# A second copy made by block transposition in a recurrence, and values as weights in window attention

## What was changed

In the recurrence, `x[:, 0]` is no longer computed by products and a subtraction: VectorE transposes `x[:, 1]` in blocks of 32x32. Up to the level before the last, the inverse is made of diagonal blocks of at most 32x32, so that this is its transpose. In the window attention the values are the weights and the turned probabilities the moving data, two heads side by side in the two halves of the array's columns; the result comes out turned. The reciprocal of each query's sum is spread over the 64 rows of a head by a product with the identity, copied out and multiplied in. The order of the attention's channels changes with it, and the load of the branch weights follows it.

```diff
# window_attention
                     pe.wait_ge(copied_a, u + 1)
                     pe.wait_ge(copied_v, u + 1)
-                    if n:
-                        pe.wait_ge(y_copied, n)
+                    pe.wait_ge(inv_done, u + 1)
+                    if u >= 2:
+                        pe.wait_ge(o_done, u - 1)
                     for j in heads:
-                        tiles = keys(n, j)
-                        first = 0 if j == 0 else 10 - len(tiles)
-                        for k, t in enumerate(tiles):
-                            mm = nc.tensor.matmul(pO[:, u % 2, j * HD:(j + 1) * HD], probT[:, u % 2, first + k],
-                                                  v[:, t, j * HD:(j + 1) * HD], start=(k == 0), stop=(k == len(tiles) - 1))
+                        nc.tensor.matmul(pO[j * HD:(j + 1) * HD, u % 2, P:2 * P],
+                                         inv[:, u % 2, j:j + 1].to_broadcast([P, HD]), ident, start=True, stop=True,
+                                         tile_position=(0, j * HD))
+                    tiles = [keys(n, j) for j in heads]
+                    count = len(tiles[0])
+                    for k in range(count):
+                        for j in heads:
+                            mm = nc.tensor.matmul(pO[j * HD:(j + 1) * HD, u % 2, 0:P],
+                                                  v[:, tiles[j][k], j * HD:(j + 1) * HD],
+                                                  probT[:, u % 2, k if j == 0 else 10 - count + k], start=(k == 0),
+                                                  stop=(k == count - 1), tile_position=(0, j * HD))
                     mm.then_inc(pv_done, 1)
-                def turn_out(n):
-                    pe.wait_ge(o_done, 4 * n + 4)
-                    for t in range(4):
-                        tr = nc.tensor.transpose(pY[:, t // 2, t % 2], out[:, n % 2, t * P:(t + 1) * P], ident)
-                    tr.then_inc(turned_out, 1)
...
+                def invert(u):
+                    p = u % 2
+                    dve.wait_ge(rested, u + 1)
+                    if u >= 2:
+                        dve.wait_ge(pv_done, u - 1)
+                    chain(nc.vector.tensor_tensor(inv[:, p], total[:, u % 4], rest[:, u % 4], ALU.add))
+                    nc.vector.reciprocal(inv[:, p], inv[:, p]).then_inc(inv_done, 1)
                 def outputs(u):
                     n, m = STEPS[u]
-                    p = u % 2
-                    dve.wait_ge(rested, u + 1)
-                    chain(nc.vector.tensor_tensor(inv[:, p], total[:, u % 4], rest[:, u % 4], ALU.add))
-                    chain(nc.vector.reciprocal(inv[:, p], inv[:, p]))
                     dve.wait_ge(pv_done, u + 1)
-                    nc.vector.tensor_tensor(
-                        out[:, n % 2].rearrange("p (j m i) -> p j m i", j=2, i=HD)[:, :, m],
-                        pO[:, p, 0:2 * HD].rearrange("p (j i) -> p j i", i=HD),
-                        inv[:, p].unsqueeze(2).to_broadcast([P, 2, HD]), ALU.mult).then_inc(o_done, 1)
-                def copy_out(n):
-                    dve.wait_ge(turned_out, n + 1)
-                    for b in range(2):
-                        ins = nc.vector.tensor_copy(yT[:, 2 * b:2 * b + 2, n * P:(n + 1) * P], pY[:, b])
-                    ins.then_inc(y_copied, 1)
+                    if u >= 2:
+                        dve.wait_ge(o_done, u - 1)
+                    chain(nc.vector.tensor_copy(spread[:, u % 2], pO[:, u % 2, P:2 * P]))
+                    nc.vector.tensor_tensor(yT[:, m, n * P:(n + 1) * P], pO[:, u % 2, 0:P], spread[:, u % 2], ALU.mult
+                                            ).then_inc(o_done, 1)
                 for u in range(len(STEPS)):
+                    invert(u)
                     copy(u)
                     if u:
                         outputs(u - 1)
-                    if u and u % 4 == 0:
-                        copy_out(u // 4 - 1)
                     if u + 2 < len(STEPS):
                         maxima(u + 2)
# recurrence, TensorE
-                        pe.wait_ge(pool_done[d], PO.at(i, "lv", 0))
-                        pe.sem_inc(passed, 1)
-                        done(d, turned(d, 3, lambda sl, m, cp: b["lv"][:, 0, sl]))
...
-                            if lv < LEVELS - 1:
-                                products(d, 1, every, (of(b["x"][:, 1]), of(b["t"])))
                             done(d, products(d, 2, every, (of(b["t"]), of(b["x"][:, 1]))))
# recurrence, VectorE
+                def turn_blocks(b):
+                    x = b["x"].rearrange("p q s i -> p q (s i)")
+                    return nc.vector.transpose(x[:, 0], x[:, 1])
...
-                        nc.vector.scalar_tensor_tensor(b["x"][:, 1], b["lv"][:, 0], -1.0, eyes, ALU.mult, ALU.add)
-                        dve.wait_ge(pe_done[d], PE.at(i, "m0"))
-                        nc.vector.scalar_tensor_tensor(b["x"][:, 0], tiles(banks[d][:, 3]), -1.0, eyes,
-                                                       ALU.mult, ALU.add).then_inc(dve_done[d], 1)
+                        chains[d](nc.vector.scalar_tensor_tensor(b["x"][:, 1], b["lv"][:, 0], -1.0, eyes, ALU.mult,
+                                                                 ALU.add))
+                        turn_blocks(b).then_inc(dve_done[d], 1)
                     for lv in range(1, LEVELS):
                         for d in dirs:
                             b = w[d]
                             dve.wait_ge(pe_done[d], PE.at(i, "x", lv))
-                            q = 0 if lv < LEVELS - 1 else 1
-                            own = b["x"][:, q:2].rearrange("p q s i -> p q (s i)")
-                            nc.vector.tensor_tensor(own, own, banks[d][:, 1 + q:3], ALU.subtract
-                                                    ).then_inc(dve_done[d], 1)
+                            own = b["x"][:, 1].rearrange("p s i -> p (s i)")
+                            last = nc.vector.tensor_tensor(own, own, banks[d][:, 2], ALU.subtract)
+                            if lv < LEVELS - 1:
+                                chains[d](last)
+                                last = turn_blocks(b)
+                            last.then_inc(dve_done[d], 1)
# merge of the branches
+def load_branch(eng, w, mats, m, loaded):
+    by_heads = mats[0].rearrange("(j m i) c -> j i m c", j=2, i=HD)
+    for j in range(2):
+        eng.dma_start(w[64 * j:64 * j + 64, 0], by_heads[j][:, :, m * P:(m + 1) * P]).then_inc(loaded, 16)
+    eng.dma_start(w[:, 1], by_tiles(mats[1])[:, :, m * P:(m + 1) * P]).then_inc(loaded, 16)
```

More of the change, by code:

```diff
@@ L1039, in window_attention @@
         rest, total = (s.sb(x, [P, 4, 2]) for x in ("rest", "total"))
-        out = s.sb("out", [P, 2, H * HD])
+        spread = s.sb("spread", [P, 2, P])
         pS, pO = s.ps("pS", [P, 2, 3 * 512]), s.ps("pO", [P, 2, 512])
-        pY = pO[:, :, P:3 * P].rearrange("p b (t i) -> p b t i", i=P)
         loaded, ready, s_full, max_done, sums = (s.sem("loaded"), s.sem("ready"), s.sem("s_full"), s.sem("max"),
@@ L1047, in window_attention @@
         side_done = s.sem("side")
-        o_done, turned_out, y_copied, chain_sem = s.sem("o"), s.sem("turned_out"), s.sem("y_copied"), s.sem("chain")
+        o_done, inv_done, chain_sem = s.sem("o"), s.sem("inv_done"), s.sem("chain")
         with nc.Block() as block:
@@ L1123, in _ @@
                         scores(u + 2)
-                    if u and u % 4 == 0:
-                        turn_out(u // 4 - 1)
                 weigh(len(STEPS) - 1)
-                turn_out(NB - 1)
             @block.scalar
@@ L1225, in _ @@
                 outputs(len(STEPS) - 1)
-                copy_out(NB - 1)
 def prepare_recurrence(nc, name, cst, ident, rkv, lora_a, lora_b, k_k, gate_g2, kk, lora_in, g_dram):
@@ L1389, in recurrence @@
     dirs = (0, 1)
-    PE = Order([("gb",), ("gk",), ("tb",), ("tv",), ("m0",)] + [(x, lv) for lv in range(1, LEVELS) for x in "tx"] +
+    PE = Order([("gb",), ("gk",), ("tb",), ("tv",)] + [(x, lv) for lv in range(1, LEVELS) for x in "tx"] +
                [(x, c) for c in cs for x in ("rhs", "u", "y", "s")], [("y", c) for c in cs], CT)
@@ L1393, in recurrence @@
                [(x, c) for c in cs for x in ("rhs", "u")])
-    DV = Order([("gb",), ("gk",), ("m0",)] + [("x", lv) for lv in range(1, LEVELS)] +
+    DV = Order([("gb",), ("gk",)] + [("x", lv) for lv in range(LEVELS)] +
                [(x, c) for c in cs for x in ("y", "s")], [("y", c) for c in cs], CT)
@@ L1515, in turn @@
                             pe.wait_ge(pool_done[d], PO.at(i, "lv", lv))
-                            pe.wait_ge(dve_done[d], DV.at(i, "m0") if lv == 1 else DV.at(i, "x", lv - 1))
+                            pe.wait_ge(dve_done[d], DV.at(i, "x", lv - 1))
                             if lv == 1:
@@ L1653, in turn @@
                 def turn(i, final):
-                    chains = [Chain(dve, dve_chain[d], i, 3) for d in dirs]
```

(16 more changed lines are left out.)

## The computation

```python
def latent_window_attention(q, k, v, kc, vc, sink):          # 8 query heads on 2 key heads, HEAD_DIM 64
    s_loc = einsum('bnqgrd,bnkgd->bngrqk', qb, kb) * scale   # 128 queries by 3 x 128 keys around them
    s_ctx = einsum('bnqgrd,bcgd->bngrqc', qb, kc) * scale    # 256 context keys
    p = softmax(concatenate([s_loc, s_ctx, s_sink]))
    return p_loc @ vb + p_ctx @ vc

def step(S, inp):                                            # wkv7_scan, both directions, 256 + 1024 tokens
    sa = einsum('bhvk,bhk->bhv', S, -kk_t)
    S = S * w_t[:, :, None, :] + sa[..., None] * b_t[:, :, None, :] + v_t[..., None] * k_t[:, :, None, :]
    y = einsum('bhvk,bhk->bhv', S, r_t)

(ga * (ya @ w_branch_attn) + gr * (yr @ w_branch_rwkv)) @ w_out
```

## Baseline

| | |
|---|---|
| median of three runs | 4792.77 us (4792.47 to 4793.12) |
| profiled execution: its time, its span | 4792.26 us, 4790.4 us |
| TensorE busy in the whole span | 4342.4 us, 91% |
| recurrence, 805 to 1466 us: TensorE, VectorE, ScalarE, GpSimd busy | 613.8, 307.2, 171.8, 284.1 us |
| granted clock there | 0.99 |
| window attention, 378 to 540 us: TensorE, VectorE, ScalarE busy | 150.9, 117.2, 79.0 us |
| granted clock there | 0.97 |

### Profiler output for the unedited kernel

The page is one execution under the profiler, slowest core; times in us unless marked ns, Lnnn a source line. Parts: engine busy times, 40 slices in busy tenths (PEclk is TensorE's granted clock), DMA queues, the critical chain, the costliest instruction groups (busy, mean ns, idle before and its releaser), DMA issues. The chain is left out here.

```text
span 4790.4 us, 90175 instructions
## 1 busy us (share of the span) xinstructions
PE 4342.4 (91%) x39650; PEld 3482.5 (73%) x39650; DVE 2104.8 (44%) x3024; ACT 1363.5 (28%) x2020; POOL 1158.9 (24%) x891
## 2 busy tenths in 40 slices
PE   6998996999998989999998889997999698998798
PEld 3877885899994467888876748873777484886676
DVE  2017544454444125324323135416667504443897
ACT  2114202222222011000012123314666312332675
POOL 2320122444442122333321112121122111311212
PEclk9999997999999999999999889997999888999999
DMA  7310110000006411111112100017999301002898
GB/s 282 101 49 7 45 27 27 4 4 4 4 4 254 140 49 40 48 48 48 48 63 82 35 19 5 10 49 290 305 304 293 101 22 39 5 19 79 314 371 303
DMA packets 320293, 471.97 MB, mean 99 GB/s; under 512 B 43409, under 2 KB 201066, under 8 KB 310738
## 3 DMA queue, kind: packets, MB, share of 16 engines
q1 hardware_dynamic: 299474, 391.22, 23.7%
q0 software_dynamic: 17024, 63.11, 4.7%
q10 hardware_dynamic: 3456, 12.58, 0.7%
HBM read 416.52 MB, written 50.33 MB: 97 GB/s over the span
## 5 line engine op out<-in xcount | busy, mean ns | idle before, releaser
L3978 DVE TENSOR_TENSOR l_experts_lo<-l_raw_room,l_experts_hi 128x1024 fp32r<-128x1024 f32 x256 | 299.7, 1220 | 48.8 <-ACT l_experts_hi L3911 48.4
L3911 ACT ACTIVATE l_experts_hi<-l_raw_room 128x1024 fp32r<-128x1024 f32 x256 | 255.3, 1058 | 62.6 <-DMA l_raw_room<-in_w_up_dram 39.1
L185 PE MATMUL mlp_ps<-h_hi,mlp_w_hi 128*128 128x512 f32 x512 | 202.1, 395 | 7.8 <-DVE h_lo L595 7.8
L1745 POOL TENSOR_TENSOR rec_lv<-rec_ab,rec_masks 128x512 f32<-128x512 f32 x120 | 145.0, 1226 | 247.5 <-DVE rec_ab L1662 160.6
L185 PE MATMUL mlp_ps<-h_lo,mlp_w_hi 128*128 128x512 f32 x512 | 201.1, 393 | 0.0
L185 PE MATMUL mlp_ps<-h_hi,mlp_w_lo 128*128 128x512 f32 x512 | 200.9, 392 | 0.0
L1681 DVE TENSOR_TENSOR rec_x<-rec_x,rec_all_ps 128x1024 f32<-128x1024 f32 (+1 forms) x100 | 111.4, 1114 | 193.3 <-PE rec_all_ps L1463 193.3
L2326 ACT ACTIVATE mlp_hid_hi<-mlp_pos 128x1024 f32 x32 | 34.0, 1062 | 570.3 <-DVE mlp_pos L2336 570.3
L160 POOL CAST mlp_w_hi<-mlp_w 128x1024 fp32r<-128x1024 f32 x64 | 66.4, 1038 | 498.6 <-issue 228.3
L185 PE MATMUL mlp_ps<-mlp_hid_hi,mlp_w_lo 128*128 128x512 f32 x448 | 174.5, 389 | 0.0
L185 PE MATMUL mlp_ps<-mlp_hid_lo,mlp_w_hi 128*128 128x512 f32 x448 | 174.5, 389 | 0.0
(11 more groups left out here) (746 smaller groups left out, 11691.2 us busy)
## 6 DMA issues: line engine op xcount, KB each, us to landing
l_raw_room<-in_w_gate_dram SPq DMA_DIRECT2D x128, 512.0 KB, 6.7
l_raw_room<-in_w_up_dram SPq DMA_DIRECT2D x128, 512.0 KB, 8.0
l_experts_raw_down<-in_w_down_dram SPq DMA_DIRECT2D x64, 1024.0 KB, 8.7
rec_out_w_ada<-in_w_ada_dram SPq DMA_DIRECT2D x24, 1024.0 KB, 12.1
mlp_w<-in_w_mlp_up_dram SPq DMA_DIRECT2D x32, 512.0 KB, 3.8
mlp_w<-in_w_mlp_down_dram SPq DMA_DIRECT2D x32, 512.0 KB, 3.4
l_choose_w_ada<-in_w_ada_dram POOLq DMA_DIRECT2D x16, 1024.0 KB, 16.2
l_in_w<-in_w_in_dram SPq DMA_DIRECT2D x18, 512.0 KB, 4.0
```

The source lines that it names most:

```text
L185: mm = self.nc.tensor.matmul(ps[0:rows, c, 0:n], w[b][:, k, 0:rows], x[:, k, t0:t0 + n], start=(k + j == 0), stop=(k == kt - 1 and j == 2))
L1745: nc.gpsimd.tensor_tensor(b["lv"][:, lv % 2], b["ab"][:, :, 0], masks[:, d, lv].unsqueeze(1).to_broadcast([P, 8, RCH]), ALU.mult).then_inc ...
L3911: nc.scalar.activation(hi[:, q % RING], piece(e, u), ACT.Copy).then_inc(hi_done, 1)
L3978: nc.vector.tensor_tensor(lo[:, q % RING], piece(e, u), hi[:, q % RING].bitcast(F32), ALU.subtract).then_inc(lo_done, 1)
```

## Timing with the edit

The kernel now needs 1.4% less time.

| | before | after |
|---|---|---|
| median, us | 4792.94 (4 runs, 4792.47 to 4799.7) | 4724.93 (4 runs, 4717.35 to 4727.96) |
| ratio after to before | | 0.9861 (0.9848 to 0.9874) |
| profiled execution: time, span | 4792.26, 4790.4 | 4727.96, 4726.1 |
| start of the attention's first product | 366.1 | 361.3 |
| attention, from there to the next stage's first product | 174.0 | 167.1 |

The account below looks back on a forecast made before the run. TensorE's products bound the old recurrence, one direction's chain the new; VectorE closes the attention's loop. 4793 - 48 (recurrence) + 6 (attention) gave 4751 us, 4727 to 4783 in 8 of 10 cases.

Parts of the forecast that it names:

- the attention's term: Window attention: VectorE closes the loop; 12 us added on 32 steps, about 6 back, net 6 us slower.
- The recurrence, forecast 48 us: Recurrence: 6.3 us less a turn, of which side work and slowed transpositions may take back 1.5; ten turns give about 48.
- the chain of one direction: Recurrence level after the change: product, copy, product, VectorE and gaps in sequence bound it, 5.1 us in all.
- and little else: Old recurrence level without side work: its 6.24 us period holds six blocks of products, 0.94 us apart, and little else.
- The block that turned the first level: Start of each recurrence turn: taking away the two turned blocks saves 1.9 us a turn.
- The transposition, forecast 0.7 us: Recurrence, after the subtraction: a 128x512 transposition on VectorE, estimated at 0.7 us from a subtraction of the same size.
- The forecast's strongest way to a slower kernel: Recurrence: lower TensorE clock and 1.2 us transpositions, six more us a turn; with attention's loss 4810 us; slower given 0.07.
- a loss of 12 us: Window attention: sum and reciprocal, 0.4 us with gaps, ahead of the copy releasing the next scores; 12 us on 32 steps.
- a gain of "about 6": Window attention: dropping the final turning and its copies gives about 6 us back.

## Review

### Why the prediction was wrong

The prediction was 4751 us with a range of 4727 to 4783; the kernel took 4724.93, 2 us under it. The main cause of the gain is the recurrence: 53.7 of 64.3 us between two profiles, 55.5 us when that part was changed alone. There VectorE no longer waits for the block of products that made x's first copy (a block is one direction's 32 products, 0.94 us of TensorE). The forecast had that side right. It was wrong in the sign of the attention's term, and its range had no room for the scatter between executions.

**The recurrence, forecast 48 us, measured 53.7.** The forecast said that the chain of one direction would bound a level once TensorE has fewer blocks, at 5.1 us instead of 6.24. The trace shows 5.29 for one direction and 5.68 for the other in a level with some of VectorE's side work. The cause is shown by two kernels that gave TensorE an unread block back, per direction, on the four levels that had lost one. Put behind the signal that VectorE waits for, the blocks made the stage 8 us longer; put ahead of it, 50 us. TensorE made the same number of products in both (17184 matmul records). So what counts most is not that TensorE has less to do, but that VectorE starts one block of 0.94 us earlier in each level and direction. The forecast read the old level of 6.24 us as six blocks of products "and little else"; six blocks without a gap took 5.66 us, and the rest of the 6.24 was TensorE's wait before 1247.12 us for VectorE, whose subtraction of 1245.80 ended at 1247.02. The block that turned the first level counts beside it: TensorE had no gap there, and with it put back in the recurrence (beside an edit in the attention, read from its own stage) the recurrence grew by 15 to 20 us, where the forecast had 19. The two returned pieces come to 65 to 70 us, 11 to 16 more than the 53.7 gained. The 0.2 us by which subtraction and transposition together are longer than the old subtraction would, on forty levels, be 8 of them, an estimate; the rest stays open.

**The transposition, forecast 0.7 us, measured 0.711.** The subtraction fell from 1.22 to 0.69 us, so subtraction and transposition together are about 0.2 us longer than the subtraction of before. That VectorE is now on the path was right, and stronger than forecast: with every transposition made twice the stage grew by 73 us for 71 us of VectorE's time, part of it through a lower clock. The forecast's strongest way to a slower kernel was a transposition of 1.2 us together with the lower clock. The slow transposition did not come: the longest of the hundred took 714 ns, although GpSimd was busy for 284 of 606 us. The lower clock came in part, 0.96 for 0.99 over the stage. In each of the nine turns that have VectorE's side work TensorE stands still for 2.8 us and the clock then fell; in the kernel before, with 2.36 us, it fell in four of nine. Its turns with such a fall took 66.9 to 68.7 us, the three before them without one 65.8 to 67.6, 1.2 us less in the mean. An estimate from these few turns is that the five further falls took some 6 us of the gain.

**The attention, forecast 6 us slower, measured 6.9 faster. This is the step that failed.** The forecast was a loss of 12 us, from sum and reciprocal now standing ahead of the copy that releases the next scores, and a gain of "about 6" from the final turning and its copies. The loss was right in kind and a third too large. A step took 5.18 us instead of 4.90, 0.28 where 0.4 was forecast, since a small operation overlaps the end of the one before it (the copy started at 443.06 us, 0.08 before the reciprocal's end). With the reciprocal moved behind the copy again, a step took 4.90 and the stage 159.3 us, 7.8 less. The same run sizes the gain: 159.3 is 14.7 us under the 174.0 of before, where the forecast had 6. In the kernel before every fourth step took 6.15 us, 1.25 more than its neighbours, because VectorE's next mask addition waited for the turned products and then for two copies. TensorE's row, and VectorE's, of the kernel before:

```profile
460.50 0.66 PE L1113 MATMUL window_pO<-ident,window_out 128*128 128x128 f32 x4
```

```profile
453.47 0.69 DVE L1194 COPY window_probT<-window_pS 128x512 f32<-128x512 f32 x1
...
458.37 0.69 DVE L1194 COPY window_probT<-window_pS 128x512 f32<-128x512 f32 x1
...
461.19 0.76 DVE L1212 COPY y<-window_pO 128x256 f32<-128x256 f32 x2 [1.54 <-PE window_pO L1113]
461.86 0.76 DVE L1178 TENSOR_TENSOR window_pS<-window_pS,window_window 128x256 f32<-128x256 f32 x2
```

The copies began at 461.19 after 1.54 us of waiting, and the addition at 461.86, 3.49 us after the copy that released its scores had begun (458.37). In the plain step before, the addition came at 455.70, 2.23 us after that copy (453.47). From step 5 to step 28, counted between the steps' maxima, the lost reciprocal and the won turning nearly cancel (126.0 us before, 124.4 after). The rest was in no term: the last four steps and what follows them took 28.2 us and now take 23.6. From the last step's maxima to the next stage it was 8.7 us, with two sets of products on the values (3.68 us) and a turning in line; with sets of 1.04 us and no turning it is 6.0. In the kernel before TensorE also had the lower clock twice near the end of the stage (0.66 from 508 to 512 us, 0.65 from 526.7 to 531.5); in the kernel after it was 1.00 from 500 us on.

**The scatter.** 4.8 us of the difference of the profiles lie ahead of the attention, where nothing changed; eight profiled executions began the attention anywhere from 361.3 to 367.6 us, and the kernel before ran from 4779 to 4798 us in 19 runs. Changed one at a time, the two parts give 55.5 and 5.6 us, 61 together, against 68 measured beside each other first. With the attention's true term the forecast would have been 4738 us, and a range as wide as the stated one around it would have held the measured time; the last 13 us are 6 of an undersized recurrence term and this scatter.

The load of the branch weights in other pieces shows nothing: from the merge's first product to the end both kernels take 3235 us.

### What to carry to other kernels

When an engine is busy nine tenths of a loop, ask which of its work stands ahead of a signal that another engine waits for; here moving the same work behind the signal was worth 42 of 50 us. Where an engine closes a loop, a small operation costs its time ahead of the releasing one and nothing in the wait behind it. For work done every n-th step, compare the period of that step with its neighbours' instead of adding up its instructions, and count the tail of a stage apart.

### What the runs showed of the hardware

- A block transposition of 128x512 f32 from SBUF to SBUF took 711 ns in all of 100 cases (maximum 714), as long as a subtraction of that size with an operand in PSUM (686), and did not change beside GpSimd. The operation that forms the first x from two SBUF operands of the same size took 897 to 1247 ns in the same stage; why it varied was not measured. The Trainium skill, Vector Engine (DVE) Microarchitecture Reference, section 3.8 The reshape front-end and per-opcode configuration, says that the 32x32 transposition is pipelined to sustain one element per cycle per lane. The trace shows no penalty for it: 711 ns beside the 686 ns of an ordinary subtraction of 512 elements per lane.
- Two products of 128x64 weights and 128 moving columns, in the two halves of the array's columns, came every 57 ns (twenty records in 1.13 us of weight loads); the records with 128x128 weights and 64 moving columns of before came every 117 ns (2.34 us for twenty). In the loop these products are not what VectorE waits for; at the end of the attention's stage, where they stand in line, the change in them and the missing turning were worth 2.7 us together.
- TensorE's granted clock fell after its longer stops, and not after every one. In the turn shown of the kernel after, TensorE stood still for 2.83 us ahead of 1189.85; from 1190 to 1195 the granted clock was 0.50, that is 1.2 GHz, and from 1196 to 1200 it was 1.00, 2.4 GHz. The kernel after has nine such stops in the recurrence (2.82 or 2.83 us), and in the four microseconds behind each the granted clock was 0.50 to 0.68. In the kernel before the stop in that place was 2.36 us; behind the first five of its nine the clock stayed at 1.00, behind the last four it was 0.58 to 0.66. The rows are two stretches of the kernel after:

```profile
1190.00:1195.00 5.00, 5.00 (x96) 5.00 (x95) 1.40 (x2) 2.17 (x3) 4.77 (x5) 0.50 0.02 3
1196.00:1200.00 4.00, 3.42 (x108) 3.17 (x104) 3.90 (x7) 1.82 (x3) 0.58 (x1) 1.00 0.01 4
```
